# Last stage of a hybrid decoder step: one GpSimd chain moved ahead of a weight scaling, eight squares summed on VectorE, the last gates moved ahead of a norm

## The chip, the cores and the metric

The kernel runs on all 8 cores of one Trainium2 chip. Each core takes one sequence of the batch and 16 of the 128 single-token samples, and runs the same program without talking to the others. The metric is the time of the slowest core in device microseconds. Each core has TensorE (matrix products; PE in the rows), VectorE (DVE), ScalarE (ACT), GpSimd (POOL) and SyncE (SP, which only starts transfers). Every engine works through its own list of instructions in order and waits on semaphores that the others raise. TensorE's clock has two levels here, 1.2 and 2.4 GHz; the profile gives the granted clock as a share of the upper one.

## The reference, cut to what matters

The last stage computes, for each token, the second half of the feed-forward block, a gated projection of a side input p, and the final norm:

```python
x = x + (hf * hf) @ w_down                                   # hf = relu(rmsnorm(x) @ w_up)
gate = jax.nn.sigmoid((rmsnorm(x, norm_ple) @ w_ple_gate).astype(f32))
x = x + (gate * (p @ w_ple_proj).astype(f32)).astype(x.dtype)
y = rmsnorm(x, norm_final)
# rmsnorm(x, g) = x * rsqrt(mean(x * x) + EPS) * g
```

The width is 1024, the feed-forward width 4096, the side input has 256 columns. A core has 2048 tokens of its sequence and 16 samples, 2064 in all.

## The kernel before, in words

**Tiles.** The first 1920 tokens lie in 15 tiles of 128 tokens, with the tokens across the partitions (`xr(t)`, t = 0 to 14, 128x1024 fp32). The other 144 tokens form block 4, which lies transposed, with the features across the partitions (`xb(4)`, eight pieces of 128x144). A norm of a tile is then a sum along a row; a norm of block 4 is a sum over partitions and pieces: ScalarE squares the eight pieces into two buffers in turn (`square4`, L817), another engine adds them up into `nacc` (L1383 and L1387 on GpSimd in the function `total`, L1245 and L1249 on VectorE in `total3`), and a product with ones (`ones4`) sums over the partitions.

**The last stage** begins when the last products with w_up are done. TensorE first forms block 4's down projections (`down_last`), then loops over s = 0 to 16: in step s it forms the down projection of tile s (`down_rows`, 16 matmuls of 128x512), transposes the normed tile s-1 (`turned`, L529, eight matmuls), and forms the side and gate products of tile s-2 (`gate_rows`, 4 and 16 matmuls). The sums for block 4 (`ones4(2)`) stand in step 1, block 4's gates in step 4.

**What a tile passes through.** VectorE adds the down projection to the residual (L1128, two halves). ScalarE squares the tile and sums each row (`square_rows`, L828). GpSimd turns the sum into the reciprocal root (`rs_rows`: L1392 scales and adds, L1393 raises to the power -0.5, each 128x1). VectorE scales the tile by it (`normed_rows`, L1140, both inputs in SBUF). TensorE transposes it, ScalarE copies it out of PSUM (`moved`, L839), TensorE forms the gate product, ScalarE takes tanh of it (`gate`, L894), VectorE multiplies it by the side product (`gated_ple`, L1236, one input in PSUM), GpSimd adds the result to the tile (`added`, L1444, two halves). Then the final norm goes the same way: L828, L1392, L1393, and VectorE's L1256 (`final_rows`), after which SyncE sends the tile out (L1563).

**What sets the order.** Nothing plans it: the order on each engine is that of the loops written out for that engine. On GpSimd, ahead of its loop, stand the load of the side projection's weights w_pp (L1433), their scaling by one half in place (`wpp`, L1435, 128x2048 bf16), and `total(2)`. In each step s GpSimd does `rs_rows(3, s-3)` for the final norm, `rs_rows(2, s)` for the gate's norm, then `added(s-2)`. PSUM's eight banks are taken in a ring, each product waiting for the engine that emptied its bank.

Of the kernel before, what the change touches and what calls it, by code (L numbers as in the profile page):

```python
# [8 lines left out]
ALU = mybir.AluOpType  # L9
# [8 lines left out]
NR = 15  # L18
# [125 lines left out]
def build():  # L144
# [27 lines left out]
    with ExitStack() as st:  # L172
# [148 lines left out]
        def pe_program(pe, k, banks):  # L321
# [13 lines left out]
            def ones(ring, j, tb, src, waits_for):  # L335

                b = bank(ring, ACT, 'ones', j, tb)
                pe.wait_ge(*waits_for)
                group(Pf(b)[:, 0:WIDTH[tb]], [(ones_f, src)], 'ones', j, tb)
# [190 lines left out]
                inst.then_inc(*PE.up('tr', j, t))  # L530

            def ones4(j):
                ones('all', j, 4, nacc, (POOL if j < 3 else DVE).at('ss', j, 4))

            def up(fb, tb):
                for fc in range(4):
# [111 lines left out]
        def act_program(act, k, banks):  # L648
# [161 lines left out]
            def square4(j, fo):  # L810

                if fo >= 2:
                    act.wait_ge(*(POOL if j < 3 else DVE).at('sqfree', j, fo - 2))
                elif j > 1:
                    act.wait_ge(*POOL.at('sqfree', j - 1, fo + 6))
                act.wait_ge(*(DVE.at('x', j, 4, fo) if j < 3 else POOL.at('x', 3, 4, fo)))
                act.activation(out=sqb[fo % 2], in_=xb(4)[:, fo, :], func=AF.Square).then_inc(*ACT.up('sq', j, 4, fo))  # L817

# [77 lines left out]
            for fo in range(8):  # L896
                square4(2, fo)
            for s in range(NR + 3):
                if s >= 3:
                    square_rows(3, s - 3)  # L900
                if 1 <= s < NR + 1:
                    moved(2, s - 1)
                if s < NR:
                    square_rows(2, s)
                if s == 1:
                    rs4(2)
                if 2 <= s < NR + 2:
                    gate(512, 'gr', s - 2, 0)
                    gate(512, 'gr', s - 2, 1)
                if s == 4:  # L910
                    for fo in range(8):
                        gate(144, 'pg', 4, fo)
                if s == 5:
                    for fo in range(8):
                        square4(3, fo)
                if s == 7:
                    rs4(3)

        def dve_program(dve, k, banks):
# [317 lines left out]
                                         op0=ALU.add, op1=ALU.mult).then_inc(*DVE.up('out', *key))  # L1237
                DVE.table['dve', ('u', i)] = DVE.n

            def total3():  # L1240
                for fo in range(1, 8):
                    dve.wait_ge(*ACT.at('sq', 3, 4, fo))
                    if fo == 1:
                        dve.wait_ge(*PE.at('ones', 2, 4))
                        dve.tensor_tensor(out=nacc, in0=sqb[0], in1=sqb[1], op=ALU.add).then_inc(*DVE.up('ss', 3, 4))  # L1245
                        DVE.table['dve', ('sqfree', 3, 0)] = DVE.n
                    else:
                        dve.wait_ge(*DVE.now())
                        dve.tensor_tensor(out=nacc, in0=nacc, in1=sqb[fo % 2], op=ALU.add).then_inc(*DVE.up('ss', 3, 4))  # L1249
                    DVE.table['dve', ('sqfree', 3, fo)] = DVE.n  # L1250

            def final_rows(t):
                if t == 0:
# [3 lines left out]

            dve.wait_ge(*k['out_s'].at('n'))
            downs(7, 4)
            for s in range(NR + 3):  # L1260
                if s < NR:
                    resid_rows(2, s, 'dr', 7)
                if s >= 3:
                    final_rows(s - 3)
                if 2 <= s < NR + 2:
                    gated_ple(512, ('gr', s - 2, 0), ('pr', s - 2, 0))
                if s < NR:
                    normed_rows(2, s)
                if 2 <= s < NR + 2:
                    gated_ple(512, ('gr', s - 2, 1), ('pr', s - 2, 1))  # L1270
                if s == 2:
                    normed(2, 4, range(8), rst)
                if s == 4:
                    for fo in range(8):
                        gated_ple(144, ('pg', 4, fo), ('pp', 4, fo))
                if s == 5:
                    total3()
                if s == 8:
                    normed(3, 4, range(8), rst)

        def pool_program(pool, k, banks):
# [149 lines left out]
            pool.dma_start(out=pTb.rearrange("p k n -> p (k n)"), in_=pT_d).then_inc(*k['pT'].up('w'))  # L1431
            pool.wait_ge(*PE.at('up', 7, 3, UP7[-1]))
            pool.dma_start(out=wpp.rearrange("p k n -> p (k n)"), in_=w_pp).then_inc(*k['wpp'].up('w'))  # L1433
            pool.wait_ge(*k['wpp'].at('w'))
            pool.tensor_scalar(out=wpp, in0=wpp, scalar1=0.5, scalar2=None, op0=ALU.mult).then_inc(*POOL.up('wpp'))  # L1435
            total(2)

            nu = [0]

# [5 lines left out]
                POOL.table['pool', ('xa', i)] = POOL.n  # L1445

            for s in range(NR + 3):
                if s >= 3:
                    rs_rows(3, s - 3)
                if s < NR:  # L1450
                    rs_rows(2, s)
                if 2 <= s < NR + 2:
                    for half in range(2):
                        if half == 0:
                            pool.wait_ge(*DVE.at('xn', 2, s - 2))
                        added(xr(s - 2)[:, half * 512:half * 512 + 512], 512, 'xr', 3, s - 2, half)
                if s == 4:
                    pool.wait_ge(*DVE.at('h', 2, 4, 7))
                    for fo in range(8):
                        added(xb(4)[:, fo, :], 144, 'x', 3, 4, fo)  # L1460
# [213 lines left out]
```

## Time and profile before

| what | value |
|---|---|
| median of 3 runs, slowest core | 976.71 us (973.94 to 981.26) |
| profiled execution, its own time | 977.4 us |
| span of its slowest core (core 6) | 975.8 us |
| spans of the eight cores | 963.0 to 975.8 us |
| busy in the span of core 6: PE / DVE / ACT / POOL | 850.9 / 562.4 / 325.2 / 226.4 us |
| last stage on core 6 | from 811.5 us to the end |
| busy in the last stage (164.5 us): PE / DVE / ACT / POOL | 135.87 / 90.48 / 74.83 / 80.78 us |

The profile is of one execution, told for core 6, its slowest. The time of that execution is 1.6 us above the span, which is what lies around the span; it is 0.7 us above the median of the runs. Times inside the rows are microseconds from the start of the span.

### The profile page before, as it was taken

What the parts mean: (1) busy time and instruction counts of PE and PEld (TensorE: products, weight loads), DVE (VectorE), ACT (ScalarE), POOL (GpSimd) and SP (SyncE); (2) the same over time, 40 slices, a digit from 0 to 9 for tenths busy, and PEclk for the clock granted to TensorE, in tenths of its full rate; (3) what the DMA queues carried; (4) which work ended last, traced back from release to release, by engine and by line L of the source; (5) the groups of instructions that cost most, each with busy time, mean ns of one, the idle gap of its engine ahead of it and who ended that gap; (6) DMA issues with size and microseconds to landing.
All of it is one profiled execution on the core that took longest, in us unless ns stands there. A gap on an engine that the chain in (4) does not pass through costs nothing.

```text
span 975.8 us, 16106 instructions; the slowest of 8 cores (963.0 to 975.8 us)
## 1 busy us (share of the span) xinstructions
PE 850.9 (87%) x5000; PEld 442.9 (45%) x5081; DVE 562.4 (58%) x980; ACT 325.2 (33%) x707; POOL 226.4 (23%) x274
## 2 busy tenths in 40 slices
PE   0697999877777787999899999999999997999993
PEld 0343545533434344445554544545454454454441
DVE  3464234666756557767565765666665642556763
ACT  2433236433334344642221111211111132446552
POOL 1000028644334112110110010101000004264563
PEclk9889999989988899999999999999999999899998
DMA  7750144316135482122153051514118041011111
GB/s 182 185 148 14 33 84 104 110 44 163 42 110 109 144 144 74 44 65 44 45 90 84 23 109 44 130 44 112 41 32 163 1 88 44 20 47 65 68 75 78
DMA packets 18867, 79.15 MB, mean 81 GB/s; under 512 B 2770, under 2 KB 3538, under 8 KB 14562
## 3 DMA queue, kind: packets, MB, share of 16 engines
q0 software_dynamic: 4464, 29.91, 17.1%
q1 hardware_dynamic: 14322, 48.21, 14.9%
q8 instruction: 45, 0.74, 0.3%
q14 instruction: 36, 0.29, 0.1%
HBM read 94.97 MB, written 13.08 MB: 111 GB/s over the span
## 4 chain that ended last, share of the span: by engine, by line
PE 74%; DVE 10%; issue 6%; DMA 5%; ACT 2%; POOL 1%; DVEq 0%; ACTq 0%; POOLq 0%; SPq 0%
PE psum L332 71%; DVE arena L931 2%; DMA arena<-w_in 2%; DMA arena<-sC 2%; DMA arena<-xT 2%; PE psum L529 1%; DVE arena L1060 1%; DVE arena L1028 1%; DVE arena L1027 1%; DVE arena L1079 1%; DVE arena L1140 1%; DMA arena<-w_pp 1%; DVE arena L1045 1%; ACT arena L828 1%; PE psum L485 1%
## 5 line engine op out<-in xcount | busy, mean ns | idle before, releaser
L332 PE MATMUL psum<-arena 128*128 128x512 bf16 (+4 forms) x4347 | 813.9, 345 | 52.2 <-DVE arena L931 19.1
L332 PEld LDWEIGHTS psum<-arena 128*128 128x128 bf16 (+1 forms) x4428 | 400.4, 100 | 435.0 <-issue 87.6
L1128 DVE TENSOR_TENSOR arena<-arena,psum 128x512 f32<-128x512 f32 x240 | 160.3, 685 | 39.1 <-PE psum L332 38.9
L853 ACT ACTIVATE arena<-psum 128x512 f32<-128x512 f32 (+2 forms) x160 | 82.0, 515 | 296.7 <-PE psum L332 283.2
L1165 DVE TENSOR_TENSOR arena<-arena,psum 128x512 bf16<-128x512 f32 (+2 forms) x160 | 92.3, 584 | 132.0 <-ACT arena L853 130.2
L1374 POOL DMA_DIRECT2D arena<-w_down x8 | 4.4, 546 | 284.3 <-DVE arena L1120 153.0
L828 ACT ACTIVATE arena<-arena 128x1024 bf16<-128x1024 f32 x45 | 47.3, 1050 | 56.5 <-POOL arena L1444 48.0
L1444 POOL TENSOR_TENSOR arena<-arena 128x512 f32<-128x512 f32 (+1 forms) x38 | 47.0, 1258 | 15.5 <-DVE arena L1236 15.4
L1140 DVE SCALAR_TENSOR_TENSOR arena<-arena 128x1024 bf16<-128x1024 f32 x30 | 39.4, 1313 | 17.2 <-POOL arena L1393 13.5
L931 DVE SCALAR_TENSOR_TENSOR arena<-arena 128x512 bf16<-128x512 f32 (+3 forms) x64 | 31.9, 570 | 24.3 <-ACT arena L657 24.3
L839 ACT ACTIVATE arena<-psum 128x1024 bf16<-128x1024 bf16 x30 | 30.4, 1016 | 36.1 <-PE psum L529 36.1
L1256 DVE SCALAR_TENSOR_TENSOR arena<-arena 128x1024 f32<-128x1024 f32 x15 | 19.2, 1283 | 32.8 <-POOL arena L1393 32.8
L459 PE MATMUL psum<-arena 128*128 128x128 bf16 x64 | 6.3, 223 | 32.9 <-DVE arena L1060 32.9
L529 PE MATMUL psum<-arena 128*128 128x128 bf16 x240 | 18.9, 225 | 17.6 <-DVE arena L1140 17.6
L1356 POOL TENSOR_TENSOR arena<-arena 128x4 f32<-128x4 f32 x16 | 16.3, 1020 | 76.8 <-DVE arena L1089 76.7
L1398 POOL TENSOR_TENSOR arena<-arena 128x1024 f32<-128x1024 f32 x8 | 16.7, 2093 | 66.0 <-DMA arena<-sC 66.0
L1236 DVE SCALAR_TENSOR_TENSOR arena<-arena,psum 128x512 f32<-128x512 f32 (+1 forms) x38 | 22.7, 605 | 14.4 <-ACT arena L894 11.1
L1022 DVE TENSOR_TENSOR arena<-arena,psum 128x512 f32<-128x512 f32 (+2 forms) x20 | 11.7, 584 | 30.0 <-PE psum L332 15.2
L529 PEld LDWEIGHTS psum<-arena 128*128 128x128 bf16 x240 | 16.0, 100 | 26.0 <-issue 21.2
L765 ACT ACTIVATE arena<-arena 128x512 f32<-128x512 f32 (+2 forms) x20 | 12.8, 639 | 43.4 <-DVE arena L1022 34.5
L780 ACT ACTIVATE arena<-arena 128x516 bf16<-128x516 f32 x15 | 9.5, 637 | 46.7 <-DVE arena L1079 33.1
L1318 POOL TENSOR_TENSOR arena<-arena 128x512 f32<-128x512 f32 x16 | 17.9, 1120 | 25.6 <-ACT arena L737 24.9
(190 smaller groups left out, 580.6 us busy)
## 6 DMA issues: line engine op xcount, KB each, us to landing
arena<-w_up POOLq DMA_DIRECT2D x8, 1024.0 KB, 10.4
arena<-w_down POOLq DMA_DIRECT2D x8, 1024.0 KB, 9.0
arena<-sC SPq DMA_DIRECT2D x16, 512.0 KB, 4.3
yT<-arena SPq DMA_DIRECT2D x15, 512.0 KB, 2.6
arena<-xT SPq DMA_DIRECT2D x6, 1024.0 KB, 8.1
arena<-xR SPq DMA_DIRECT2D x3, 2048.0 KB, 10.1
arena<-gscr SPq DMA_DIRECT2D x16, 256.0 KB, 3.6
sCo<-arena SPq DMA_DIRECT2D x8, 512.0 KB, 2.7
```

The lines of the kernel that those rows point to most:

```text
L332: inst = pe.matmul(out, l, r, start=(i == 0), stop=(i == len(pairs) - 1))
L529: inst = pe.transpose(out=Pb(b)[:, kc * 128:(kc + 1) * 128], in_=xn[t % 2][:, kc * 128:(kc + 1) * 128], identity=identb)
L828: act.activation(out=sqr, in_=xr(t), func=AF.Square, accum_out=ssr[:, j - 1, t:t + 1]).then_inc(*ACT.up('sr', j, t))
L839: act.activation(out=hT[:, :, tok(t)], in_=Pb(banks.of('tr', j, t)).rearrange("p (k t) -> p k t", k=8), func=AF.Copy).then_inc(*ACT.up('ou ...
L853: act.activation(out=rtmp[i % 2][:, 0:n], in_=Pf(banks.of('up', fb, fc, tb))[:, 0:n], func=AF.Relu).then_inc(*ACT.up('relu', i))
L931: dve.scalar_tensor_tensor(out=hT[:, kc, cols(tb)] if j < 3 else xb(tb)[:, kc, :], in0=xb(tb)[:, kc, :], scalar=gcol[:, j, kc:kc + 1], in1 ...
L1128: dve.tensor_tensor(out=xr(t)[:, hs], in0=xr(t)[:, hs], in1=Pf(banks.of(*key, t, half)), op=ALU.add).then_inc(*DVE.up('out', *key, t, half))
L1140: dve.scalar_tensor_tensor(out=xn[t % 2], in0=xr(t), scalar=rsr[:, j - 1, t:t + 1], in1=gB, op0=ALU.mult, op1=ALU.mult).then_inc(*DVE.up(' ...
L1165: dve.tensor_tensor(out=hid[fb % 2][:, fc, cols(tb)], in0=rtmp[i % 2][:, 0:n], in1=Pf(banks.of('up', fb, fc, tb))[:, 0:n], op=ALU.mult).th ...
L1236: dve.scalar_tensor_tensor(out=ut[i % 4][:, 0:n], in0=tht[i % 2][:, 0:n], scalar=1.0, in1=Pf(banks.of(*key))[:, 0:n], op0=ALU.add, op1=ALU ...
L1256: dve.scalar_tensor_tensor(out=xr(t), in0=xr(t), scalar=rsr[:, 2, t:t + 1], in1=gF, op0=ALU.mult, op1=ALU.mult).then_inc(*DVE.up('yr', t))
L1444: pool.tensor_tensor(out=x, in0=x, in1=ut[i % 4][:, 0:n], op=ALU.add).then_inc(*POOL.up(*key))
```

## The change

Three things are changed, all in the last stage.

First, on GpSimd, the reciprocal root of tile 0 (`rs_rows(2, 0)`) stands ahead of the wait for w_pp and of the scaling of w_pp; before, it stood behind both and behind `total(2)`. Second, the sum of block 4's squares for the gate's norm (`total(2)`) is done by VectorE, between block 4's residuals and those of tile 0, with the same code that already summed them for the final norm; ScalarE and TensorE wait for VectorE in place of GpSimd there. Third, in steps 16 and 17 of the loops of ScalarE, VectorE and GpSimd the final norm of tiles 13 and 14 stands behind the gate and the addition of that step, where it stood ahead; in steps 3 to 15 nothing moves.

```diff
@@ PE: ones4
-                ones('all', j, 4, nacc, (POOL if j < 3 else DVE).at('ss', j, 4))
+                ones('all', j, 4, nacc, (POOL if j < 2 else DVE).at('ss', j, 4))
@@ ACT: square4
-                    act.wait_ge(*(POOL if j < 3 else DVE).at('sqfree', j, fo - 2))
+                    act.wait_ge(*(POOL if j < 2 else DVE).at('sqfree', j, fo - 2))
@@ ACT: loop
-                if s >= 3:
+                if 3 <= s < NR + 1:
                     square_rows(3, s - 3)
...
                 if 2 <= s < NR + 2:
                     gate(512, 'gr', s - 2, 0)
                     gate(512, 'gr', s - 2, 1)
+                if s >= NR + 1:
+                    square_rows(3, s - 3)
@@ DVE
-            def total3():
+            def total(j):
...
             downs(7, 4)
+            total(2)
             for s in range(NR + 3):
                 if s < NR:
                     resid_rows(2, s, 'dr', 7)
-                if s >= 3:
+                if 3 <= s < NR + 1:
                     final_rows(s - 3)
...
+                if s >= NR + 1:
+                    final_rows(s - 3)
...
@@ POOL
             pool.dma_start(out=wpp.rearrange("p k n -> p (k n)"), in_=w_pp).then_inc(*k['wpp'].up('w'))
+            rs_rows(2, 0)
             pool.wait_ge(*k['wpp'].at('w'))
             pool.tensor_scalar(out=wpp, in0=wpp, scalar1=0.5, scalar2=None, op0=ALU.mult).then_inc(*POOL.up('wpp'))
-            total(2)
...
             for s in range(NR + 3):
-                if s >= 3:
+                if 3 <= s < NR + 1:
                     rs_rows(3, s - 3)
-                if s < NR:
+                if 0 < s < NR:
                     rs_rows(2, s)
...
+                if s >= NR + 1:
+                    rs_rows(3, s - 3)
```

In the changed file the lines lie two to six lower, so L1140 is L1142 there, L1392 and L1393 are L1397 and L1398, L1435 is L1441, and L1444 is L1449.

On GpSimd at the start of the last stage, the rows before are:

```order
L1433 DMA arena<-w_pp 128x2048
L1435 TENSOR_SCALAR arena<-arena 128x2048
L1383 TENSOR_TENSOR arena<-arena 128x144
L1387 TENSOR_TENSOR arena<-arena 128x144 x6
L1392 TENSOR_SCALAR arena<-arena 128x1
L1393 TENSOR_TENSOR arena<-arena 128x1
L1392 TENSOR_SCALAR arena<-arena 128x1
```

and in the changed kernel, at the same place on GpSimd:

```order
L1438 DMA arena<-w_pp 128x2048
L1397 TENSOR_SCALAR arena<-arena 128x1
L1398 TENSOR_TENSOR arena<-arena 128x1
L1441 TENSOR_SCALAR arena<-arena 128x2048
L1397 TENSOR_SCALAR arena<-arena 128x1
L1398 TENSOR_TENSOR arena<-arena 128x1
```

The root of tile 0 is now the first computation after the load is started, the scaling of w_pp is the instruction right behind it, and the seven additions of block 4 are gone. On VectorE, at the same place of the changed kernel, these additions are the second and third row (L1122 is block 4's residual, L1130 a tile's residual, L1142 a tile's norm for the gate):

```order
L1122 TENSOR_TENSOR arena<-arena,psum 128x144 x8
L1247 TENSOR_TENSOR arena<-arena 128x144
L1251 TENSOR_TENSOR arena<-arena 128x144 x6
L1130 TENSOR_TENSOR arena<-arena,psum 128x512 x2
L1142 SCALAR_TENSOR_TENSOR arena<-arena 128x1024
L1130 TENSOR_TENSOR arena<-arena,psum 128x512 x2
```

They stand ahead of the residual of tile 0; the rest of VectorE's order is as before up to the last two steps. At the very end of ScalarE's list the rows before are (L828 squares a tile, L839 copies a transposed one, L894 is tanh of a gate product):

```order
L839 ACTIVATE arena<-psum 128x8x128
L894 ACTIVATE arena<-psum 128x512 x2
L828 ACTIVATE arena<-arena 128x1024
L894 ACTIVATE arena<-psum 128x512 x2
L828 ACTIVATE arena<-arena 128x1024
```

and in the changed kernel:

```order
L839 ACTIVATE arena<-psum 128x8x128
L894 ACTIVATE arena<-psum 128x512 x4
L828 ACTIVATE arena<-arena 128x1024 x2
```

The gates of tile 14 now follow those of tile 13 directly, and the squares of tiles 13 and 14 come last.

## Rows read from the trace of the kernel before

**Rows 1.** Window of core 6: busy us PE, PEld, DVE, ACT, POOL, granted clock, DMA.

```profile
811.50:976.00 164.50, 135.87 (x793) 69.56 (x804) 90.48 (x130) 74.83 (x137) 80.78 (x107) 0.94 0.16 59
```

**Rows 2.** Chain of waits at the start of the last stage (start us, us, what).

```profile
811.93 5.77 DMA arena<-w_pp
...
827.14 1.14 ACT arena L828 x2
...
829.52 1.29 DVE arena L1140
```

**Rows 3.** Timeline of GpSimd there (start us, us, engine, line, operation, idle before).

```profile
817.86 5.39 POOL L1435 TENSOR_SCALAR arena<-arena 128x2048 bf16<-128x2048 bf16 x1 [5.39 <-DMA arena<-w_pp]
...
824.38 3.64 POOL L1387 TENSOR_TENSOR arena<-arena 128x144 f32<-128x144 f32 x6 [0.67 <-ACT arena L817]
...
828.77 0.58 POOL L1393 TENSOR_TENSOR arena<-arena 128x1 f32<-128x1 f32 x1
```

**Rows 4.** Timeline of PE there, core 6.

```profile
818.67 3.62 PE L332 MATMUL psum<-arena 128*128 128x512 bf16 x16
830.96 1.01 PE L529 MATMUL psum<-arena 128*128 128x128 bf16 x8 [8.67 <-DVE arena L1140]
...
838.13 0.61 PE L529 MATMUL psum<-arena 128*128 128x128 bf16 x8
```

**Rows 5.** Timeline of PE at the same place of core 0.

```profile
819.39 1.01 PE L529 MATMUL psum<-arena 128*128 128x128 bf16 x8 [9.35 <-DVE arena L1140]
...
825.22 0.61 PE L529 MATMUL psum<-arena 128*128 128x128 bf16 x8
```

**Rows 6.** Windows of core 6 around that idle time, with the granted clock.

```profile
822.30:831.00 8.70, 0.04 (x1) 0.07 (x2) 1.48 (x2) 2.86 (x8) 5.10 (x10) 0.76 0.00 0
831.00:838.10 7.10, 6.88 (x25) 3.42 (x27) 2.89 (x4) 2.65 (x5) 0.75 (x2) 0.57 0.00 0
```

**Rows 7.** Timeline of VectorE: last of block 4's residuals, then tile 0.

```profile
815.49 0.30 DVE L1120 TENSOR_TENSOR arena<-arena,psum 128x144 f32<-128x144 f32 x1 [0.20 <-PE psum L332]
...
818.94 0.69 DVE L1128 TENSOR_TENSOR arena<-arena,psum 128x512 f32<-128x512 f32 x1 [1.04 <-PE psum L332]
```

**Rows 8.** Timeline of VectorE: the seven additions for the final norm.

```profile
876.33 0.60 DVE L1245 TENSOR_TENSOR arena<-arena 128x144 f32<-128x144 f32 x1
...
879.64 0.72 DVE L1249 TENSOR_TENSOR arena<-arena 128x144 f32<-128x144 f32 x2 [0.23 <-ACT arena L817]
```

**Rows 9.** Timeline of GpSimd and VectorE when tile 14's root is ready.

```profile
949.57 0.38 POOL L1392 TENSOR_SCALAR arena<-arena 128x1 f32<-128x1 f32 x1 [1.06 <-ACT arena L828]
...
950.39 0.55 POOL L1393 TENSOR_TENSOR arena<-arena 128x1 f32<-128x1 f32 x1 [0.44 <-POOL arena L1392]
...
950.98 1.09 POOL L1444 TENSOR_TENSOR arena<-arena 128x512 f32<-128x512 f32 x1
951.11 2.04 DVE L1140 SCALAR_TENSOR_TENSOR arena<-arena 128x1024 bf16<-128x1024 f32 x1 [0.27 <-POOL arena L1393]
```

**Rows 10.** Timeline in an earlier stage: a GpSimd TENSOR_SCALAR and a VectorE operation.

```profile
162.75 0.69 POOL L1327 TENSOR_SCALAR arena<-arena 128x512 bf16<-128x512 bf16 x1
...
162.87 0.57 DVE L1089 SCALAR_TENSOR_TENSOR arena<-arena 128x4 f32<-128x4 f32 x1
```

**Rows 11.** All of L1089: duration ns min/median/max, first and last start.

```profile
L1089 DVE SCALAR_TENSOR_TENSOR arena<-arena x16: 161/163/579, 152.8 to 343.4; 128x4 f32<-128x4 f32 x16
```

**Rows 12.** Timeline of the end, all engines.

```profile
957.44 3.90 PE L332 MATMUL psum<-arena 128*128 128x512 bf16 x16 [1.43 <-ACT arena L839]
958.63 1.28 DVE L1236 SCALAR_TENSOR_TENSOR arena<-arena,psum 128x512 f32<-128x512 f32 x2
...
959.46 2.14 POOL L1444 TENSOR_TENSOR arena<-arena 128x512 f32<-128x512 f32 x2 [2.13 <-DVE arena L1236]
...
962.80 1.06 ACT L894 ACTIVATE arena<-psum 128x512 f32<-128x512 f32 x2
...
970.67 1.28 DVE L1256 SCALAR_TENSOR_TENSOR arena<-arena 128x1024 f32<-128x1024 f32 x1 [4.14 <-POOL arena L1393]
```

More of the change, by code:

```diff
@@ L812, in square4 @@
                 if fo >= 2:
-                    act.wait_ge(*(POOL if j < 3 else DVE).at('sqfree', j, fo - 2))
+                    act.wait_ge(*(POOL if j < 2 else DVE).at('sqfree', j, fo - 2))
                 elif j > 1:
-                    act.wait_ge(*POOL.at('sqfree', j - 1, fo + 6))
+                    act.wait_ge(*(POOL if j < 3 else DVE).at('sqfree', j - 1, fo + 6))
                 act.wait_ge(*(DVE.at('x', j, 4, fo) if j < 3 else POOL.at('x', 3, 4, fo)))
@@ L1238, in gated_ple @@
                 DVE.table['dve', ('u', i)] = DVE.n
-            def total3():
+            def total(j):
                 for fo in range(1, 8):
-                    dve.wait_ge(*ACT.at('sq', 3, 4, fo))
+                    dve.wait_ge(*ACT.at('sq', j, 4, fo))
                     if fo == 1:
-                        dve.wait_ge(*PE.at('ones', 2, 4))
-                        dve.tensor_tensor(out=nacc, in0=sqb[0], in1=sqb[1], op=ALU.add).then_inc(*DVE.up('ss', 3, 4))
-                        DVE.table['dve', ('sqfree', 3, 0)] = DVE.n
+                        dve.wait_ge(*PE.at('ones', j - 1, 4))
+                        dve.tensor_tensor(out=nacc, in0=sqb[0], in1=sqb[1], op=ALU.add).then_inc(*DVE.up('ss', j, 4))
+                        DVE.table['dve', ('sqfree', j, 0)] = DVE.n
                     else:
                         dve.wait_ge(*DVE.now())
-                        dve.tensor_tensor(out=nacc, in0=nacc, in1=sqb[fo % 2], op=ALU.add).then_inc(*DVE.up('ss', 3, 4))
-                    DVE.table['dve', ('sqfree', 3, fo)] = DVE.n
+                        dve.tensor_tensor(out=nacc, in0=nacc, in1=sqb[fo % 2], op=ALU.add).then_inc(*DVE.up('ss', j, 4))
+                    DVE.table['dve', ('sqfree', j, fo)] = DVE.n
             def final_rows(t):
@@ L1276, in dve_program @@
                 if s == 5:
-                    total3()
+                    total(3)
                 if s == 8:
```

## The prediction

> **What bounds the kernel now.** I read the windows first, then the chain of waits, then the timelines of single engines at the two places that the change touches. Over the last stage TensorE is busy 135.87 of 164.5 us and no other engine more than 90.48 [rows 1], so what counts are the places where TensorE waits, and the tail after its last product.
>
> The first place is the start of the stage. TensorE ends the down projections of tiles 0 and 1 at 822.3 and then has nothing until 830.96, when the normed tile 0 comes from VectorE: 8.67 us idle [rows 4]. The chain of waits says why [rows 2, 3]: the load of w_pp is started at 811.93 and is there at 817.7; GpSimd scales it for 5.39 us; only then does it add up block 4's squares, in turn with ScalarE (823.2 to 828.0); ScalarE has to finish these squares before it squares tile 0 (827.14); then come L1392, L1393 and VectorE's L1140, which ends at 830.81. The idle time also costs clock: the granted clock is 0.76 in the idle stretch and 0.57 in the 7.1 us behind it, mostly the 1.2 GHz level [rows 6]. On core 6 the second transposition starts 7.17 us after the first, on core 0 5.83 us [rows 4, 5]: the difference, 1.3 us, is what the low clock costs core 6; on core 0 the second tile's norm sets that step anyway.
>
> The second place is the tail. TensorE's last product ends at 961.3; VectorE's last instruction starts at 970.67 [rows 12]. Between them stands a chain of one engine after another: square of tile 13, then the gates of tile 14, then the addition, the square, the root and the norm of tile 14.
>
> **The change, front part.** The scaling and the sum leave the path in front of ScalarE's squares of tile 0. What comes in their place:
>
> (1) VectorE's seven additions. They can start when block 4's residuals end, at 815.8 [rows 7]. The same seven took from 876.33 to 880.36, 4.0 us [rows 8]; the first of them took 0.60 where the others have 0.31 to 0.36, under a GpSimd addition that is not there now, so I take 3.6 us, to 819.3. Bounds: seven at 0.36 without any wait for squares are 2.5; GpSimd's own turn with ScalarE took 4.8, from the scaling's end to 828.02 [rows 3]. The work is hidden in part: the residual of tile 0 waits for TensorE until 818.94 in any case [rows 7].
>
> (2) Tile 0's residual, two instructions of 0.69 overlapping a little, now starts at 819.2 and ends at 820.5 (before: 819.6). The delay of 0.9 us is the whole price of having VectorE do the sum.
>
> (3) From there to the root. L828 starts about 0.15 after the residual, and from L828's start to the end of L1393 it is 2.21 us (827.14 to 829.35) [rows 2, 3]. The root is ready at 822.85.
>
> (4) The norm L1140. **Here the change meets what it has left in the way.** The next instruction on GpSimd is the scaling of w_pp, whose data have been there since 817.7. Rows 9 show exactly this pair: L1393 ends at 950.94, the next ready GpSimd instruction starts at 950.98, VectorE's L1140, which waits for the same L1393, at 951.11, and it then takes 2.04 us in place of 1.28. It ends at 953.15, 1.08 after GpSimd's instruction. So L1140, with both inputs in SBUF, stands still until GpSimd's instruction is through, and it loses the race by 0.13 us. That a GpSimd TENSOR_SCALAR in bf16 does it too is seen from L1089 [rows 10]: it starts 0.12 after it, takes 0.57 where its usual is 0.163 [rows 11], and ends with it at 163.44. An operation with one input in PSUM is not held: L1128 at 818.94 keeps its 0.69 under the very same scaling [rows 3, 7]. So I expect: scaling from 822.9 to 828.3 (5.39 us [rows 3]), L1140 held from about 823.0, its end at 828.3 + 1.08 = 829.35. Before, it ended at 830.81. **The front gains 1.5 us, not the 6.5 that the list of instructions promises.**
>
> The Trainium skill (SBUF — State Buffer, section "Who interferes with whom") says that a VectorE instruction with two SBUF inputs and a GpSimd instruction that reads SBUF exclude each other, and that whichever starts first keeps the pair "for the whole instruction". This trace agrees for instructions up to 1.09 us; that it also holds through one of 5.39 us is by the page. By that rule the front gives 1.5 us; if a long instruction let VectorE in between, it would give some 6.
>
> (5) Behind L1140 the order is as before: on VectorE the residual of tile 1 is queued behind the held norm, and ScalarE, GpSimd and TensorE wait for these in turn, so the second tile's chain moves by the same 1.5 us. Nobody needs the scaled w_pp before the side product of tile 0, behind the second transposition (838.1 before, about 836 after), so its later end at 828.3 costs nothing of itself. TensorE is idle from 822.3 to 829.5, 7.2 us in place of 8.7, and I expect the clock to fall again: over the idle stretch before it was already 0.76 [rows 6]. On core 6 the clock's return then decides between almost nothing (it comes back at the same moment as before; TensorE is the later one) and 2.8 us (the return is early enough, as on core 0 [rows 5]). The middle is 1.5.
>
> **The change, tail.** Up to step 15 all is as before. In step 16 ScalarE's gate of tile 14 no longer waits behind the square of tile 13. First half: its product ends at 959.2 (eight of 16 matmuls from 957.44), and VectorE's L1236 for tile 13 ends its first at 959.32, so the tanh runs 959.45 to 960.05. Second half: product's end at 961.34, tanh to 962.05 (0.6 each, by 1.06 for two overlapping ones), L1236 to 962.85. GpSimd adds tile 13's halves to 961.60 as before, tile 14's first to 962.7 and second from 963.0 to 964.05 (1.09 each [rows 9]). The square of tile 13 on ScalarE, 962.05 to 963.2, fits beside this; that of tile 14 follows at 964.2 to 965.4. On GpSimd the root of tile 13 now stands behind the second addition: 964.1 to 965.0; VectorE's norm of tile 13 runs 965.15 to 966.45. The root of tile 14 could start at 965.55, but L1392 under a norm of VectorE ends with it (0.38 for 0.19, ending at 949.95, as L1256, begun at 948.62, ended) [rows 9]: 966.45, then L1393 to 967.15 and the last norm at 967.3. Before it was 970.67 [rows 12]. **The tail gains 3.4 us.** Bounds: without that hold-up 4.2; if the square or the second product is some 0.7 later than I have it, 2.7. The transfer out of tile 13 now starts 2.1 us ahead of that of tile 14 in place of 6.6. They may get in each other's way; I leave the 3.8 us from the last norm's end (971.95) to the span's end as they are and keep 0.5 for this in the range.
>
> **Sum.** Profiled execution 977.4 - 1.5 - 3.4 = 972.5. It stood 0.7 above the median, so the same 4.9 off the median of 976.71 gives **971.8 us**, 0.5% less. A measurement of this kernel can tell about 1% from no change.
>
> **Rivals.** (a) The norm is not held by the scaling, because GpSimd starts later than I think or gives way. Then L1140 ends at 824.3, TensorE idles 2 us, and the clock probably stays up. GpSimd's scaling ends at 828.3 (829.6 if it is itself held by the norm), the root of tile 1 follows at 829.2, its norm ends at 830.6 and the second transposition starts at 830.8 in place of 838.1 on core 6, or of 830.96 + 5.8 = 836.8 at core 0's pace: 6.0 to 7.3 us. With the tail 9.4 to 10.7: 966.0 to 967.3, and 968 in the variant in brackets. Against it stand rows 9 and 10. (b) The tail's gain does not come, because something other than ScalarE's order holds the gates: 976.7 - 1.5 = 975.2. Rows 12 speak against it, the tanh starts at 962.80 with its product long there. (c) Slower than before: the clock. A stay at the low level behind the idle time is what no list of instructions bounds. Each us at 1.2 GHz in which TensorE is the bound costs half a us of work; the gain of 4.9 is eaten when the low level lasts 9.8 us longer than before, to about 847 on core 6. At 12 us longer the result is 977.8. For it: 0.57 over 7.1 us after an idle stretch [rows 6]; against it: it was back by 838.1, and the idle stretch gets shorter.
>
> **Chances.** Forecast with the hold 0.80 (969.7 to 974.5 by the bounds above: front 0 to 2.8, tail 2.7 to 4.2, 0.5 for the transfers); (a) 0.09; (b) 0.08; (c) 0.03. The runs of one kernel spread over 973.94 to 981.26, so the range takes a further 0.7 below and above: 968.5 to 975.2. Faster by over 1% means under 966.9: the better half of (a), 0.06. Slower by over 1% means over 986.5: 0.02. Within 1%: 0.92.
>
> **What would show it.** In the changed profile: VectorE's additions between 815.8 and 819.3; L1393's counterpart for tile 0 ending near 822.9 and the scaling right behind it; L1142 of tile 0 with a duration of some 6.4 us; the first transposition near 829.5; TensorE idle for about 7 us before it; at the end four tanh in a row on ScalarE, and the two last norms of VectorE about 2.1 us apart. I am wrong in the front if L1142 of tile 0 takes 1.3 us, and in the tail if the last norm comes more than 7 or less than 5.3 us after TensorE's last product: 6.0 by my numbers, against 9.3 before.

## The result and the profile after

The changed kernel takes 969.31 us in the median against 976.87 us before, with six runs each. In two of the changed kernel's runs, at 1079 us, four cores show a lower granted clock; they count in this median, which is 968.54 us without them, 8.3 less than before, and such runs count in no ratio of this document. The ratio is **0.9907, 95% interval 0.9877 to 0.9936**, or 9.1 us less (6.3 to 12.0). The forecast was 4.9 us less. The slowest core's span is 967.1 us (cores 3 and 6; the rows below are of core 3).

The windows at the start of the last stage, of the changed kernel (us; PE, PEld, DVE, ACT, POOL busy; granted clock; DMA). They answer to [rows 6]:

```profile
822.50:828.00 5.50, 1.21 (x10) 1.24 (x11) 5.34 (x3) 0.10 (x1) 4.80 (x1) 0.82 0.00 0
828.00:833.80 5.80, 5.80 (x18) 2.23 (x18) 1.88 (x2) 2.56 (x5) 0.77 (x2) 0.58 0.00 0
```

The clock has fallen here as before: 0.82 and 0.58, where [rows 6] have 0.76 and 0.57. The timeline of the changed kernel's GpSimd, VectorE and PE in the same place (start, duration, engine, line, operation, idle time before it), for [rows 3, 4, 7]:

```profile
821.35 0.57 POOL L1398 TENSOR_TENSOR arena<-arena 128x1 f32<-128x1 f32 x1
821.91 5.38 POOL L1441 TENSOR_SCALAR arena<-arena 128x2048 bf16<-128x2048 bf16 x1
```

```profile
814.77 0.30 DVE L1247 TENSOR_TENSOR arena<-arena 128x144 f32<-128x144 f32 x1
...
817.62 0.72 DVE L1251 TENSOR_TENSOR arena<-arena 128x144 f32<-128x144 f32 x2 [0.23 <-ACT arena L817]
818.26 1.28 DVE L1130 TENSOR_TENSOR arena<-arena,psum 128x512 f32<-128x512 f32 x2
822.09 4.56 DVE L1142 SCALAR_TENSOR_TENSOR arena<-arena 128x1024 bf16<-128x1024 f32 x1 [2.55 <-POOL arena L1398]
826.57 1.27 DVE L1130 TENSOR_TENSOR arena<-arena,psum 128x512 f32<-128x512 f32 x2
```

```profile
826.79 1.01 PE L529 MATMUL psum<-arena 128*128 128x128 bf16 x8 [5.44 <-DVE arena L1142]
827.60 6.50 PE L332 MATMUL psum<-arena 128*128 128x144 f32 x18
833.94 0.28 PE L529 MATMUL psum<-arena 128*128 128x128 bf16 x2
```

The seven additions take from 814.77 to 818.34, 3.6 us. Tile 0's residual follows, the scaling starts as L1398 ends, and the norm L1142, begun 0.18 us later, takes 4.56 us in place of 1.28 (some 6.4 were forecast). So it does not wait for the scaling's end: it is through at 826.65, the scaling at 827.29. TensorE is idle for 5.44 us, not 8.67 and not the 7.2 of the forecast.

The end of the changed kernel, ScalarE, GpSimd, VectorE and PE in turn, for [rows 12]:

```profile
954.03 0.60 ACT L894 ACTIVATE arena<-psum 128x512 f32<-128x512 f32 x1 [1.31 <-PE psum L332]
956.05 0.60 ACT L894 ACTIVATE arena<-psum 128x512 f32<-128x512 f32 x1 [1.42 <-PE psum L332]
```

```profile
957.72 1.09 POOL L1449 TENSOR_TENSOR arena<-arena 128x512 f32<-128x512 f32 x1 [0.53 <-ACT arena L828]
958.89 0.19 POOL L1397 TENSOR_SCALAR arena<-arena 128x1 f32<-128x1 f32 x1
...
960.26 0.96 POOL L1397 TENSOR_SCALAR arena<-arena 128x1 f32<-128x1 f32 x1 [0.48 <-ACT arena L828]
```

```profile
959.89 1.28 DVE L1258 SCALAR_TENSOR_TENSOR arena<-arena 128x1024 f32<-128x1024 f32 x1 [2.32 <-POOL arena L1398]
962.04 1.28 DVE L1258 SCALAR_TENSOR_TENSOR arena<-arena 128x1024 f32<-128x1024 f32 x1 [0.86 <-POOL arena L1398]
```

```profile
952.00 3.90 PE L332 MATMUL psum<-arena 128*128 128x512 bf16 x16 [0.53 <-ACT arena L839]
```

The last product ends at 955.90 and the last norm starts at 962.04, 6.14 us later, before 9.33. L1397 of tile 14 takes 0.96 us and ends within 0.05 us of the norm of tile 13 (961.17), as expected: this hold-up is real.

And the place of [rows 9], where tile 14's root is ready; VectorE, then GpSimd:

```profile
946.26 1.28 DVE L1142 SCALAR_TENSOR_TENSOR arena<-arena 128x1024 bf16<-128x1024 f32 x1
```

```profile
945.01 0.38 POOL L1397 TENSOR_SCALAR arena<-arena 128x1 f32<-128x1 f32 x1 [1.06 <-ACT arena L828]
945.54 0.55 POOL L1398 TENSOR_TENSOR arena<-arena 128x1 f32<-128x1 f32 x1
946.42 3.12 POOL L1449 TENSOR_TENSOR arena<-arena 128x512 f32<-128x512 f32 x2 [0.34 <-DVE arena L1238]
```

Before, L1393 started at 950.39, 0.44 us after L1392 had ended, GpSimd's addition got in ahead of the norm, and the norm took 2.04 us. Now L1398 starts 0.15 us after L1397's end, the norm starts first and takes 1.28. Nothing in the diff touches this place.

To see where the time went I cut the last stage of every core's timeline at the starts of the transpositions, of the last gate product and of the last norm, and took the median of the eight cores. The stretches run from start to start, the last one from the end of the last product. The cores agree within 0.1 us in every column but the first two, where the arrival of w_pp (in the kernels with the old front: before, e2, e9) and the clock play in. All times in us.

| kernel | idle before 1st transposition | 1st to 2nd | 3rd to 14th | last transposition to last gate product | last product to last norm |
|---|---|---|---|---|---|
| before | 8.66 | 5.83 | 99.11 | 2.90 | 9.33 |
| changed | 5.44 | 5.85 | 98.75 | 2.02 | 6.14 |
| e1_front_only | 5.44 | 5.95 | 98.75 | 2.02 | 9.61 |
| e2_tail_only | 9.54 | 6.20 | 99.11 | 2.90 | 6.14 |
| e3_scale_vector | 2.16 | 5.43 | 98.75 | 2.01 | 6.43 |
| e4_sum_gpsimd | 4.59 | 5.88 | 99.10 | 2.90 | 6.14 |
| e5_halves | 2.82 | 5.86 | 99.61 | 2.01 | 6.14 |
| e6_quarters | 2.39 | 6.71 | 99.60 | 2.02 | 6.14 |
| e7_both | 1.32 | 5.43 | 98.76 | 2.02 | 6.14 |
| e8_padded | 5.44 | 7.12 | 98.75 | 2.90 | 6.14 |
| e9_vector_pad | 9.02 | 6.39 | 98.76 | 2.90 | 9.32 |
| e10_write_only | 2.16 | 5.85 | 98.75 | 2.02 | 6.14 |

From before to the changed kernel that is 3.22 + 0.36 + 0.88 + 3.19 = 7.65 us, by one execution of each, against the 8.3 and 9.1 above.

The 3.22 depends on the execution, because the load of w_pp stands in the path of the old front. From its start to its landing it took 5.57 to 7.13 us on the eight cores of before, 5.99 to 7.97 in e2 and 5.38 to 7.65 in e9, and TensorE's idle time follows it: 8.28 us on the core with the shortest load, 10.88 on the one with the longest. That core, 2 of e2, in the chain of waits and in PE's timeline:

```profile
799.17 7.97 DMA arena<-w_pp
```

```profile
820.41 1.01 PE L529 MATMUL psum<-arena 128*128 128x128 bf16 x8 [10.88 <-DVE arena L1142]
```

In the changed kernel the load took 5.50 to 7.12 us and the idle time is 5.43 or 5.44 on every core. The change has taken the load's spread out of the path too: the mean idle time of the 24 old fronts is 9.34 us, by which the front gains 3.9 us and the whole 8.3. The prediction, made from core 6 with a load of 5.77 us, left this out.

### The profile page after: what moved, and what is told of

It is laid out like the page before. It is cut to its first block, busy times and chain, and to the rows that moved or that the text cites. A ratio compares the mean times of both kernels' runs of the same rounds, so it can differ in the third digit from the quotient of the medians.

```text
span 967.1 us, 16187 instructions; the slowest of 8 cores (953.0 to 967.1 us)
## 1 busy us (share of the span) xinstructions
PE 855.9 (89%) x5081; PEld 442.1 (46%) x5081; DVE 566.4 (59%) x987; ACT 325.1 (34%) x707; POOL 225.9 (23%) x267
## 4 chain that ended last, share of the span: by engine, by line
PE 73%; DVE 10%; DMA 6%; issue 6%; ACT 3%; POOL 1%; DVEq 0%; ACTq 0%; POOLq 0%; SPq 0%
PE psum L332 70%; DVE arena L933 2%; DMA arena<-w_in 2%; DMA arena<-sC 2%; DMA arena<-xT 1%; PE psum L529 1%; DVE arena L1142 1%; DMA arena<-gscr 1%; ACT arena L828 1%; DVE arena L1081 1%; DVE arena L1029 1%; DVE arena L1030 1%; DVE arena L1062 1%; PE psum L485 1%; DVE arena L1047 1%
## 5 line engine op out<-in xcount | busy, mean ns | idle before, releaser
L332 PE MATMUL psum<-arena 128*128 128x512 bf16 (+4 forms) x4428 | 822.6, 346 | 44.8 <-DVE arena L933 19.1
L1130 DVE TENSOR_TENSOR arena<-arena,psum 128x512 f32<-128x512 f32 x240 | 160.1, 685 | 36.9 <-PE psum L332 36.7
L828 ACT ACTIVATE arena<-arena 128x1024 bf16<-128x1024 f32 x45 | 47.3, 1051 | 50.2 <-POOL arena L1449 39.9
L1449 POOL TENSOR_TENSOR arena<-arena 128x512 f32<-128x512 f32 (+1 forms) x38 | 48.0, 1283 | 12.0 <-DVE arena L1238 11.5
L1142 DVE SCALAR_TENSOR_TENSOR arena<-arena 128x1024 bf16<-128x1024 f32 x30 | 41.9, 1397 | 9.7 <-POOL arena L1398 5.9
L839 ACT ACTIVATE arena<-psum 128x1024 bf16<-128x1024 bf16 x30 | 30.4, 1016 | 39.1 <-PE psum L529 39.1
```

The costliest lines, as they stand in the source:

```text
L332: inst = pe.matmul(out, l, r, start=(i == 0), stop=(i == len(pairs) - 1))
L828: act.activation(out=sqr, in_=xr(t), func=AF.Square, accum_out=ssr[:, j - 1, t:t + 1]).then_inc(*ACT.up('sr', j, t))
L839: act.activation(out=hT[:, :, tok(t)], in_=Pb(banks.of('tr', j, t)).rearrange("p (k t) -> p k t", k=8), func=AF.Copy).then_inc(*ACT.up('ou ...
L1130: dve.tensor_tensor(out=xr(t)[:, hs], in0=xr(t)[:, hs], in1=Pf(banks.of(*key, t, half)), op=ALU.add).then_inc(*DVE.up('out', *key, t, half))
L1142: dve.scalar_tensor_tensor(out=xn[t % 2], in0=xr(t), scalar=rsr[:, j - 1, t:t + 1], in1=gB, op0=ALU.mult, op1=ALU.mult).then_inc(*DVE.up(' ...
L1449: pool.tensor_tensor(out=x, in0=x, in1=ut[i % 4][:, 0:n], op=ALU.add).then_inc(*POOL.up(*key))
```

## The experiments

**The two parts alone.** e1_front_only is the changed kernel with this taken back in each of the three loops (and likewise for `final_rows` and `rs_rows`):

```diff
-                if 3 <= s < NR + 1:
+                if s >= 3:
                     square_rows(3, s - 3)
...
-                if s >= NR + 1:
-                    square_rows(3, s - 3)
```

e2_tail_only is the kernel before with only this edit put in.

> The changed kernel with its tail put back: in steps 16 and 17 the final norm of tiles 13 and 14 stands ahead of gate and addition again. The front part stays changed. Theory (the two parts add up): TensorE's idle time at the start of the stage stays 5.44 us, from TensorE's last product to the last norm it is 9.33 us again in place of 6.14, and the kernel is 3.2 us slower than the changed one, near 972.5 us. The 0.88 us that the changed kernel gained between the last transposition and the last gate product (2.90 to 2.02 us) was not expected; if it belongs to the front part it stays at 2.02 here. Rival (the tail's reordering gives the whole gain beyond the front's 1.5 us): 975 us.

> The kernel before with only the tail's new order in steps 16 and 17. Theory: TensorE's idle time at the start of the stage is 8.7 us as before, the time from TensorE's last product to the last norm is 6.14 us, the kernel is 3.2 us faster than before: near 973.6 us. If the stretch from the last transposition to the last gate product is 2.02 us here too, that gain belongs to the tail part, if 2.90 to the front part. Rival: the tail alone gives 4 us or more, 972.8 us or less.

Measured: e1 971.95 us, ratio to before 0.9956 (0.9940 to 0.9971); e2 974.56 us, ratio 0.9972 (0.9957 to 0.9986). That is 4.3 and 2.7 us by the ratios, 7.0 in all, within the whole's 6.3 to 12.0. By the columns the parts add up: the 3.22, 0.36 and 0.88 are e1's, the 3.19 is e2's. The two columns that nobody had forecast, 98.75 for 99.11 and 2.02 for 2.90, go with the front part though they lie up to 120 us behind it. In e1 the last column is 9.61 and not 9.33; more on that below.

**What holds the norm of tile 0.** e3_scale_vector takes the scaling away from GpSimd:

```diff
@@ GpSimd
-            pool.wait_ge(*k['wpp'].at('w'))
-            pool.tensor_scalar(out=wpp, in0=wpp, scalar1=0.5, scalar2=None, op0=ALU.mult).then_inc(*POOL.up('wpp'))
@@ VectorE, behind resid_rows(2, 0)
+                if s == 0:
+                    dve.wait_ge(*k['wpp'].at('w'))
+                    dve.tensor_scalar(out=wpp, in0=wpp, scalar1=0.5, scalar2=None, op0=ALU.mult).then_inc(*DVE.up('wpp'))
```

> The changed kernel, but the projection weights are scaled by VectorE, between tile 0's residual and its norm, and not by GpSimd; nothing is computed by GpSimd while VectorE norms tile 0. Theory (GpSimd's scaling holds VectorE's norm of tile 0): that norm takes 1.28 us in place of 4.56, TensorE's idle time falls from 5.44 to about 2.2 us, the clock no longer falls there, and the kernel is 3.3 us faster than the changed one: near 966 us. Rival (the norm is long for a reason of VectorE's own or because of its other waits, not because of GpSimd): it still takes some 4.5 us, and the time is that of the changed kernel, 969.3 us, plus the 0.6 to 2 us that the scaling takes on VectorE.

It gave 964.37 us, ratio 0.9874 (0.9857 to 0.9891). VectorE and PE of its slowest core:

```profile
819.36 0.69 DVE L1268 TENSOR_SCALAR arena<-arena 128x2048 bf16<-128x2048 bf16 x1
822.00 1.28 DVE L1142 SCALAR_TENSOR_TENSOR arena<-arena 128x1024 bf16<-128x1024 f32 x1 [1.95 <-POOL arena L1401]
```

```profile
823.42 0.61 PE L529 MATMUL psum<-arena 128*128 128x128 bf16 x8 [2.17 <-DVE arena L1142]
```

The norm is at 1.28 us, the rival is out, and VectorE does in 0.69 us, in a time when it waits anyway, what takes GpSimd 5.39. e10_write_only asks what in GpSimd's instruction does the holding. It leaves the projection weights out:

```diff
-            pool.tensor_scalar(out=wpp, in0=wpp, scalar1=0.5, scalar2=None, op0=ALU.mult).then_inc(*POOL.up('wpp'))
+            pool.memset(wpp, 0.5).then_inc(*POOL.up('wpp'))
```

> The changed kernel with GpSimd's scaling of the projection weights replaced by a memset of the same 128x2048 tile at the same place, so the products with these weights are left out in effect: all weights are 0.5. Theory (what holds VectorE's norm of tile 0 is GpSimd's reading of SBUF): the norm takes 1.28 us though the memset runs beside it, and TensorE's idle time is 2.2 us, as in e3_scale_vector. Rival (any GpSimd instruction that is under way holds it): the norm is lengthened by the memset's duration less 0.17 us, up to the 1.95 us by which the hold ended early under the scaling.

The timeline of GpSimd and VectorE there:

```profile
822.83 1.79 POOL L1441 MEMSET arena<- 128x2048 bf16 x1
823.04 1.28 DVE L1142 SCALAR_TENSOR_TENSOR arena<-arena 128x1024 bf16<-128x1024 f32 x1 [2.55 <-POOL arena L1398]
```

Its one run took 965.16 us. A GpSimd instruction that only writes, begun 0.21 us ahead of the norm and still running when it ends, costs it nothing. The Trainium skill (SBUF — State Buffer, section "Who interferes with whom") says that two SBUF inputs on VectorE contend with a GpSimd instruction that reads SBUF, not with one that only writes it; by that rule, the trace agrees. How much this run can tell is limited. The memset takes 1.79 us, and the scaling lets the norm go 1.94 us before its own end (below), so a hold like the scaling's could leave no mark here. What it differs from is e6, where a reading instruction of 1.51 us costs the norm 0.24 us.

**How long it holds.** e5_halves and e6_quarters cut the scaling in two and in four instructions; the edit is that of e5, and e6 has range(4) and 512 columns:

```diff
-            pool.tensor_scalar(out=wpp, in0=wpp, scalar1=0.5, scalar2=None, op0=ALU.mult)
+            for i in range(2):
+                w2 = wpp.rearrange("p k n -> p (k n)")[:, i * 1024:(i + 1) * 1024]
+                pool.tensor_scalar(out=w2, in0=w2, scalar1=0.5, scalar2=None, op0=ALU.mult)
```

> The changed kernel with GpSimd's scaling of the projection weights cut into two instructions of 128x1024. In the changed kernel the scaling took 5.39 us and the norm of tile 0, begun 0.17 us after it, 4.56 us in place of 1.28: the norm was held for 3.3 us, not to the scaling's end. Theory (the norm is held for a share of the instruction that started first, here 0.68, then runs): the first half takes 2.7 us, the norm 1.28 + 0.68 x 2.7 - 0.17 = 2.9 us, TensorE's idle time falls from 5.44 to 3.8 us, the second half is held by the norm in its turn: near 967.7 us. Rival (the second half takes its turn before the waiting norm gets in): the norm takes 4.6 us or more again and nothing moves, 969.3 us. Second rival (the hold ends a fixed 1.8 us before a scaling's end): the norm takes 2.1 us.

> The changed kernel with the scaling cut into four instructions of 128x512. An earlier stage has such an instruction of the same size at 0.69 us. Theory (held for a share of one instruction; the cost of the scaling goes by its size): the norm of tile 0 takes 1.28 + 0.5 = 1.8 us if a quarter takes 0.69 us, 2.0 us if it takes a quarter of 5.39; TensorE's idle time is 2.7 to 3.0 us and the kernel is near 966.7 us. The sum of the four durations tells whether one large scaling is slower for its size than four small ones: 2.8 us against 5.4. Rival (the waiting norm is passed over by each next quarter): the norm takes 3.5 us or more.

e5 has a median of 966.25 us and the ratio 0.9885 (0.9842 to 0.9927), e6 a median of 977.58 us over four runs of 966.01 to 1096.97, and the ratio 0.9885 (0.9832 to 0.9938). The norm in e5, then in e6:

```profile
822.23 1.94 DVE L1142 SCALAR_TENSOR_TENSOR arena<-arena 128x1024 bf16<-128x1024 f32 x1 [2.55 <-POOL arena L1398]
```

```profile
820.77 1.52 DVE L1142 SCALAR_TENSOR_TENSOR arena<-arena 128x1024 bf16<-128x1024 f32 x1 [2.55 <-POOL arena L1398]
```

and GpSimd's scaling, merged, in each:

```profile
822.05 5.53 POOL L1443 TENSOR_SCALAR arena<-arena 128x1024 bf16<-128x1024 bf16 x2
```

```profile
820.60 5.95 POOL L1443 TENSOR_SCALAR arena<-arena 128x512 bf16<-128x512 bf16 x4
```

One instruction takes 5.39 us on 2048 columns, 2.79 on 1024, 1.51 on 512 (the first of each row above), so the price goes by size, and the expectation of 0.69 for a quarter, taken from L1327 of another stage, was wrong; why L1327 is faster on the same shape is not shown. The norm lost 3.28, 0.66 and 0.24 us. If a held norm waits and then runs its usual 1.28 us, then with its start 0.17 us after GpSimd's the hold ends 3.45, 0.83 and 0.41 us after GpSimd's start, or **1.94, 1.96 and 1.10 us before that instruction's end**. That the norm is slowed at a constant rate instead is out: under the half it is through after 1.94 us, under the whole scaling, with the same start, after 4.56. The theory of a fixed share is out too (it gave 2.9 for the half's norm, measured 1.94). That of a fixed lead, by which the hold ends a fixed time before the scaling does, fits the two larger sizes (2.1 us expected for the half's norm) and not the quarter, which would not have been held at all. Why the hold ends early stays open. e6 gives the time back at the next step: tile 1's root stands behind all four quarters, and the second transposition comes 6.71 us after the first. Both have 99.6 in the middle, 0.85 more than the changed kernel; 0.57 of it lies in the step from the sixth to the seventh transposition, in which entry 448 of GpSimd's list comes 0.40 us after the one ahead of it (at 873.8 on the slowest core of e5), a pause of the kind below; that this pause costs the 0.57 was not tested, and the other 0.3 stays open.

**Who should add up the squares.** e4_sum_gpsimd moves `total(2)` back to GpSimd, to a better place:

```diff
@@ GpSimd, behind the start of the load of w_pp
+            total(2)
             rs_rows(2, 0)
@@ VectorE
             downs(7, 4)
-            total(2)
```

> The changed kernel, but block 4's squares are added up by GpSimd again, directly behind the start of the load of the projection weights, so ahead of tile 0's root and of the scaling. Theory (what was late before was the place behind the scaling, not the engine): the additions run from 814 to 818.6 us while VectorE is still at block 4's residuals, tile 0's residual starts with TensorE's product again, 0.9 us earlier than in the changed kernel, and TensorE's idle time falls from 5.44 to 4.6 us: near 968.5 us. Rival (VectorE is the faster place for the sums, four additions in the time of three): the additions on GpSimd end after 820 us and the idle time grows to 6 us or more: 970 us or more.

966.93 us, ratio 0.9904 (0.9888 to 0.9921), idle time 4.59 us. GpSimd, then VectorE's second residual of tile 0:

```profile
814.63 3.66 POOL L1391 TENSOR_TENSOR arena<-arena 128x144 f32<-128x144 f32 x6 [0.67 <-ACT arena L817]
```

```profile
818.44 0.69 DVE L1130 TENSOR_TENSOR arena<-arena,psum 128x512 f32<-128x512 f32 x1 [1.04 <-PE psum L332]
```

The sums end at 818.3 and the residual waits for TensorE again. What cost time before was the sum's place behind the scaling, not its engine; VectorE as the place costs 0.85 us. The whole kernel is no faster than the changed one (0.9904 and 0.9907), because the 99.10 and 2.90 of before are back, 1.23 us.

**Both.** e7_both is e3 and e4 together.

> The two improvements together on top of the change: block 4's sums on GpSimd directly behind the start of the load, ahead of tile 0's root, and the scaling of the projection weights on VectorE between tile 0's residual and its norm. Theory (the gains of e3_scale_vector and e4_sum_gpsimd add up): TensorE's idle time is 5.44 - 0.85 - 3.28 = 1.3 us. Against e3_scale_vector, 964.4 us, that is 0.85 us less; but the kernels with the sums on GpSimd (before, e2_tail_only, e4_sum_gpsimd) all have 99.11 and 2.90 us in the stretches between the third and 14th and between the last transposition and the last gate product, those with the sums on VectorE 98.75 and 2.02. If that comes with the engine, e7 loses 1.2 us again: 964.8 us. If it comes from the place of an instruction in GpSimd's list, it changes here, since the scaling's two entries are gone: 963.5 us.

963.64 us, ratio 0.9859 (0.9819 to 0.9899), the fastest of all; by the ratios it cannot be told from e3 (0.9874), but the columns show 1.32 us of idle time for 2.16. The clock's row of its slowest core behind the first transposition:

```profile
823.40:828.90 5.50, 4.37 (x27) 2.26 (x28) 2.55 (x4) 2.66 (x5) 0.75 (x2) 1.00 0.00 0
```

With 1.3 us idle the clock stays at 2.4 GHz on every core. With 2.2 us it fell on one core in e3 and on five in e10, which is why e10's second column has 5.85 and e3's 5.43. And the middle is 98.76 and 2.02 with the sums on GpSimd: these two gains do not come with the engine.

**Pauses at fixed places of a list.** Entries of a list are counted here from 0 and in the order of their starts, with the waits among them. e8_padded puts 21 idle entries into GpSimd's list, far ahead of the last stage, as many as the change took out:

```diff
+            for i in range(10):
+                pool.memset(sred[:, 0:1], 0.0).then_inc(*POOL.up())
+                pool.wait_ge(*POOL.now())
+            pool.memset(sred[:, 0:1], 0.0).then_inc(*POOL.up())
             pool.wait_ge(*PE.at('up', 6, 3, 4))
```

> The changed kernel with 11 memsets of 128x1 to an unused column and ten waits, 21 entries in GpSimd's list, put in while GpSimd is idle long before the last stage. The change took 21 such entries (seven additions, 14 waits) out of GpSimd's list. In the kernels before, e2_tail_only and e4_sum_gpsimd the 577th entry, the root of tile 14, begins 0.44 us after L1392 where all others begin 0.14 us after it; in e1_front_only and e3_scale_vector the 576th begins 0.38 us late, at another operation. Theory (there is a pause of 0.3 us at a fixed place of GpSimd's list, and on the root of tile 14 it loses the race against the next addition, which costs 0.9 us): with the list at its old length the pause is back on tile 14's root, the last transposition to the last gate product takes 2.90 us in place of 2.02 and the middle 99.11 in place of 98.75, and the kernel is 1.2 us slower than the changed one, near 970.5 us. Rival (the gain came from GpSimd being less busy, or from the new order around it): 2.02 and 98.75 stay, 969.3 us.

GpSimd at tile 14's root in e8:

```profile
942.64 0.38 POOL L1397 TENSOR_SCALAR arena<-arena 128x1 f32<-128x1 f32 x1 [1.06 <-ACT arena L828]
943.46 0.55 POOL L1398 TENSOR_TENSOR arena<-arena 128x1 f32<-128x1 f32 x1 [0.44 <-POOL arena L1397]
```

The 0.44 us is back, and with it 2.90 us. The kernel's time, 967.92 us and ratio 0.9903 (0.9869 to 0.9937), missed the 970.5 of the theory; beside the changed kernel's 0.9907 it cannot show 0.88 us, but the column does. The pause is at entry 576, the wait ahead of the root (the expectation counts the root, 577). The middle stayed at 98.75: half of the theory fell. In before, e2 and e4 VectorE makes a pause of its own: entry 2107 of its list, a wait, comes 0.42 us after the one ahead of it where its like take 0.07, and the multiplication by the gate behind it (L1236) is late. Before, and e9_vector_pad, at that place:

```profile
901.27 0.69 DVE L1236 SCALAR_TENSOR_TENSOR arena<-arena,psum 128x512 f32<-128x512 f32 x1 [2.00 <-ACT arena L894]
```

```profile
899.55 0.69 DVE L1239 SCALAR_TENSOR_TENSOR arena<-arena,psum 128x512 f32<-128x512 f32 x1 [1.65 <-ACT arena L894]
```

e9 is the kernel before with 21 entries more in VectorE's list:

```diff
+            for i in range(10):
+                step(dve.memset(sred[:, 0:1], 0.0))
+            dve.memset(sred[:, 0:1], 0.0).then_inc(*DVE.up())
             for tb in UP7:
                 relu2(7, tb)
```

> The kernel before, with 21 entries more in VectorE's list (eleven memsets of 128x1 to an unused column and ten waits), put in ahead of the last squares of the hidden layer. In the kernels before, e2_tail_only and e4_sum_gpsimd VectorE's list has 2251 entries in the profile and the 2107th, a wait ahead of a gate product, comes 0.42 us after the entry ahead of it, where its like take 0.07; in the kernels with 2272 and 2253 entries no such pause falls on that place, and the stretch between the third and 14th transposition is 98.75 us in place of 99.11. Theory (a pause at a fixed place of VectorE's list, moved by the additions that the change puts in): the stretch falls to 98.75 here, all else is as before (8.7 us idle at the start, 2.90 and 9.33 us at the end), and the kernel is 0.36 us faster than before or the same. Rival (the stretch is shorter because of what runs where in the last stage): 99.11 stays.

The middle is 98.76, the rest as before. Its time, 977.39 us and ratio 0.9990 (0.9953 to 1.0027), cannot show 0.36 us; the column does. So the change gained 0.88 us by what it took out of GpSimd's list and 0.36 us by what it put into VectorE's, in both cases by moving a pause off an instruction that others wait for. In e1, where entry 576 of GpSimd's list is the first addition of tile 14, the last column has 0.28 us more; in e3, where it is the root of tile 13, 0.29. What makes the pause is not shown.

## Why the prediction was right or wrong

It forecast 971.8 us, 0.5% less. The kernel moved by 0.93%, and its interval, 0.6 to 1.2% less, lies clear of both zero and the forecast 0.5%. The time lies inside the range, near its low end, and below the 969.7 at which the bounds of the forecast with the hold ended. (By its own terms, 969.7 less 0.7, the range would have begun at 969.0, not at 968.5.)

- **(1) to (3), the sums on VectorE and tile 0's root: right.** The additions took 3.6 us as said, and the scaling stood right behind the root. On core 6, whose times the forecast used, the root was ready at 823.08, where 822.85 was forecast; TensorE was there 0.2 us later than before.
- **(4), the norm held by the scaling: the mechanism right, the size off. This is the step that failed.** The prediction had L1140 (now L1142) "held from about 823.0, its end at 828.3 + 1.08"; it was held 3.28 us and ended ahead of the scaling. All rows it rested on were of instructions of 1.09 us or less, where the hold ends 0.20 and 0.16 us before the instruction (with the usual 1.28 and 0.163 for what was held) [rows 9, 10]; in the changed kernel and e5 it ends some 1.95 us before, in e6 1.10. The front gained 3.2 us, not 1.5. The Trainium skill (SBUF — State Buffer, section "Who interferes with whom") has whoever issues first keep the shared pair for the whole instruction; the measurement does not fit this, of 5.39 us the hold lasted 3.45.
- **(5), the clock.** Core 6 had 7.17 us between its first two transpositions before and has 5.84 after, but core 3 went from 5.83 to 7.14. The median of the cores stayed, 5.83 and 5.85; it was 5.43 in e3 and e7, where the clock stayed up on seven and on all eight of the cores.
- **The tail: right within 0.2.** 3.19 us by the last column for 3.4, by the steps as written, with the hold-up of L1397 included.
- **Left out: 1.24 us** in the middle and at tile 14, from pauses at fixed places of the lists, where the prediction says that up to step 15 all is as before. I took the 2.04 us of [rows 9] as a fact of that tile's place in the loop; it was a race that a pause of 0.3 us had decided, and the row showed it: 0.44 us between L1392 and L1393.
- Sum of the misses: 1.7 in (4), 1.24 left out, less 0.2 in the tail: 2.7 us, the distance between 4.9 and the 7.65 of the columns. What lies between that and the 8.3 to 9.1 of the runs is within their noise, and the load of w_pp, in the old path and not in the new one, can account for 0.7 of it.
- **Rivals.** (a), no hold, was out in the changed kernel; e3 is that case: 12 us below before by the ratio, and it shows that its price of 6 to 7.3 us for the front was sized rightly (8.66 to 2.16 idle, 6.5). (b) is out by e2. (c) did not occur: the low clock lasted no longer than before.

## What to carry to other kernels

Before moving a small step ahead of a long GpSimd instruction, look at what VectorE does next: here a norm with two SBUF inputs lost the race by 0.13 to 0.18 us and stood for 3.28 us under an instruction of 5.39. Give the long one to an engine that is waiting, as here to VectorE for 0.69 us. Price a hold from an instruction of the same size, or bound it from both sides. If a transfer stands in the path that the change removes, look at it on all cores: its spread goes too. And a gain or loss of less than a us far from the edit can be a pause in a list that has moved: compare the stretches of all cores before looking for a cause in the dependencies.

## What the runs showed of the hardware

- GpSimd's TENSOR_SCALAR in bf16, scaling in place: 5.39, 2.79 and 1.51 us for 2048, 1024 and 512 columns. VectorE did the 2048 in 0.69 us.
- It held back a VectorE instruction with two SBUF inputs until 1.94, 1.96 and 1.10 us before its own end; a GpSimd memset of 1.79 us held nothing.
- Pauses of about 0.3 us at entries 448 and 576 of GpSimd's list and 2107 of VectorE's, the same on all eight cores, seen wherever no longer wait hides them. What makes them is not shown.
- TensorE's clock at this place, by TensorE's idle time ahead of it: it fell on all eight cores after 4.6 us (e4) and more; on three after 2.8 us (e5); on four after 2.4 us (e6), on two of these only 6 us behind the first transposition; on one (e3) and on five (e10) after 2.2 us; on none after 1.3 us (e7).
- The load of w_pp, 128x2048, took 5.38 to 7.97 us from start to landing over 32 cores (before, changed, e2, e9).
